# Differential attention: gate tiles spread over eighteen units instead of fourteen

**Profile.** The page is one execution under the profiler, slowest core; times in us unless marked ns, Lnnn a source line. Parts: engine busy times, 40 slices in busy tenths (PEclk is TensorE's granted clock), DMA queues, the critical chain, the costliest instruction groups (busy, mean ns, idle before and its releaser), DMA issues.

```text
span 2349.1 us, 32345 instructions
## 1 busy us (share of the span) xinstructions
PE 2306.0 (98%) x11370; PEld 1858.3 (79%) x11370; DVE 1264.6 (54%) x2670; ACT 994.4 (42%) x1665; POOL 1015.8 (43%) x908
## 2 busy tenths in 40 slices
PE   7999999999999999999999999999999999999998
PEld 4778878888888887887788888888888877788767
DVE  8675685743445367567676443315540163185684
ACT  7454455343433244544534444423142354333473
POOL 3452223454444453423145444445554434455472
PEclk9999999999999999999999999999999999999999
DMA  9632134323226344213442223223222221222210
GB/s 350 240 113 72 47 125 153 126 90 104 93 78 242 110 182 152 81 37 110 142 161 78 102 89 107 74 99 115 99 98 89 93 91 36 90 90 90 90 46 37
DMA packets 51846, 259.57 MB, mean 110 GB/s; under 512 B 6352, under 2 KB 16080, under 8 KB 26128
## 3 DMA queue, kind: packets, MB, share of 16 engines
q1 hardware_dynamic: 50576, 249.63, 30.6%
q0 software_dynamic: 1152, 8.39, 0.9%
HBM read 249.47 MB, written 7.34 MB: 109 GB/s over the span
## 4 chain that ended last, share of the span: by engine, by line
PE 80%; issue 10%; POOL 4%; DVE 3%; ACT 2%; DMA 1%; SPq 0%; POOLq 0%; DVEq 0%; ACTq 0%
PE bank L750 22%; PE bank L752 22%; PE bank L751 22%; POOL w_lo L603 4%; PE bank L1006 3%; PE bank L914 1%; PE bank L1011 1%; PE bank L1261 1%; PE bank L1048 1%; PE bank L903 1%; PE bank L889 1%; PE bank L1250 1%; DMA ada_early<-w_ada 1%; PE bank L1415 1%; PE bank L864 0%
## 5 line engine op out<-in xcount | busy, mean ns | idle before, releaser
L603 POOL TENSOR_TENSOR w_lo<-w_raw,w_hi 128x512 fp32r<-128x512 f32 (+2 forms) x732 | 878.3, 1232 | 1164.0 <-ACT w_hi L1467 778.9
L750 PE MATMUL bank<-h_hi,w_hi 128*128 128x512 f32 x1616 | 645.4, 399 | 2.8 <-POOL w_lo L647 2.0
L752 PE MATMUL bank<-h_hi,w_lo 128*128 128x512 f32 x1616 | 630.4, 390 | 0.0
L751 PE MATMUL bank<-h_lo,w_hi 128*128 128x512 f32 x1616 | 629.4, 389 | 0.0
L750 PEld LDWEIGHTS bank<-h_hi,w_hi 128*128 128x128 f32 x1616 | 303.8, 188 | 69.4 <-issue 8.3
L752 PEld LDWEIGHTS bank<-h_hi,w_lo 128*128 128x128 f32 x1616 | 303.3, 188 | 64.7
L751 PEld LDWEIGHTS bank<-h_lo,w_hi 128*128 128x128 f32 x1616 | 303.9, 188 | 58.9 <-issue 1.0
L1467 ACT ACTIVATE w_hi<-w_raw 128x2048 fp32r<-128x2048 f32 (+2 forms) x108 | 189.8, 1758 | 276.1 <-PE bank L752 255.2
L2376 DVE SCALAR_TENSOR_TENSOR cv<-bank,par,cv 128x511 f32<-128x511 f32 (+1 forms) x176 | 131.7, 749 | 213.5 <-ACT cv L1737 200.5
L1472 ACT ACTIVATE w_hi<-w_raw 128x2048 fp32r<-128x2048 f32 x68 | 129.9, 1910 | 125.5 <-PE bank L752 117.0
L1737 ACT ACTIVATE cv<-bank,par 128x512 f32<-128x512 f32 x88 | 68.3, 779 | 233.7 <-PE bank L752 232.0
(11 more groups left out here) (381 smaller groups left out, 3847.9 us busy)
## 6 DMA issues: line engine op xcount, KB each, us to landing
w_raw<-w_stream SPq DMA_DIRECT2D x150, 1024.0 KB, 4.9
w_raw<-w_down SPq DMA_DIRECT2D x32, 704.0 KB, 4.1
ada_mid<-w_ada SPq DMA_DIRECT2D x20, 1024.0 KB, 5.1
ada_last<-w_ada SPq DMA_DIRECT2D x12, 1024.0 KB, 4.8
ada_early<-w_ada POOLq DMA_DIRECT2D x8, 1024.0 KB, 15.7
ada_late<-w_ada SPq DMA_DIRECT2D x8, 1024.0 KB, 6.4
bias_in<-bias_scratch SPq DMA_DIRECT2D x16, 256.0 KB, 3.1
bias_in<-bias_scratch SPq DMA_DIRECT2D x16, 192.0 KB, 2.7
```

The costliest lines, as they stand in the source:

```text
L603: ins = nc.gpsimd.tensor_tensor(w_lo[r][:, part], w_raw[r][:, part], w_hi[r][:, part].bitcast(fp32), ALU.subtract)
L750: nc.tensor.matmul(out, w[0][:, cols], xh, start=first, stop=False)
L751: nc.tensor.matmul(out, w[0][:, cols], xl, start=False, stop=False)
L752: return nc.tensor.matmul(out, w[1][:, cols], xh, start=False, stop=last)
```

**Old kernel.**

- median of 3 runs: 2352.99 us (2351.89 to 2354.77)
- profiled execution: 2350.91 us, span 2349.1 us
- busy share of the span: PE / DVE / ACT / POOL: 98% / 54% / 42% / 43%
- granted TensorE clock over the span: 0.997
- PE busy in 10 us from 2220 / 2230 / 2240 / 2250 / 2260 / 2270 us: 10.00 / 10.00 / 8.50 / 9.54 / 8.21 / 9.46 us
- DVE busy in the same stretches: 4.23 / 5.09 / 7.23 / 9.69 / 8.34 / 8.02 us
- ACT busy in the same stretches: 4.36 / 6.59 / 6.81 / 8.15 / 8.00 / 8.42 us

**Reference program.**

```python
proj = h @ w_in_b[layer - N_A_LAYERS]
q = rope(proj[..., :DIFF_QK_WIDTH].reshape(b, s, DIFF_HEADS, 2, DIFF_HEAD_DIM))
gate = proj[..., DIFF_QK_WIDTH:]
o = diff_attention(q, k_shared, v_shared, lam)
o = rmsnorm(o, sub_norm_b[j]) * (1.0 - lambda_init)
o = o.reshape(b, s, DIFF_WIDTH).astype(x.dtype)
y = (o * jax.nn.silu(gate)) @ w_out_b[j]
...
# diff_attention, for one block of 128 queries and 8 heads
sc = jnp.einsum('bqhtd,bkhtd->bhtqk', q_i.astype(jnp.float32), kf) * scale
p = jax.nn.softmax(jnp.where(mask, sc, neg), axis=-1)
w = p[:, :, 0] - lam * p[:, :, 1]
return jnp.einsum('bhqk,bkhe->bqhe', w, vf)
```

**Modification.** The seven gate tiles that stand beside the units were spread at four steps a unit over units 0 to 13. Now units 0 to 11 have three steps, units 12 to 14 four, unit 15 two, and units 16 and 17 three. The first output turn (in unit 16) waits for the seventh tile's gate to be taken out of its bank instead of the eighth's; the first output step (in unit 20), which writes the eighth tile's bank, waits for that one. ScalarE's two copies of output weights move from turns 18 and 22 to 20 and 24.

```diff
-        BESIDE.append([[(1 + s // KD, s % KD) for s in range(4 * u, 4 * u + 4)] for u in range(14)])
+        BESIDE.append(beside([3] * 12 + [4] * 3 + [2, 3, 3], [(1 + s // KD, s % KD) for s in range(7 * KD)]))
...
+                if k == 0 and g == 0:
+                    pe.wait_ge(tile_evac, tdone(2, TILE2_OUTB - 1))
...
                 if i == 0 and c == 0:
-                    pe.wait_ge(tile_evac, tdone(2, TILE2_OUTB - 1))
+                    pe.wait_ge(tile_evac, tdone(2, TILE2_OUTB - 2))
...
-                if t in (18, 22):
-                    m = SLOT2_OUTB + (2 if t == 18 else 3)
+                if t in (20, 24):
+                    m = SLOT2_OUTB + (2 if t == 20 else 3)
...
-                    A_(wo[0 if t == 18 else 2][:, :], w_raw[n % 2][:, :], ACT.Copy).then_inc(w_hi_done, 1)
+                    A_(wo[0 if t == 20 else 2][:, :], w_raw[n % 2][:, :], ACT.Copy).then_inc(w_hi_done, 1)
```

**Effect.** About level: a run takes 0.33% more time than it did.

The changed kernel takes 2359.39 us (median of 8 runs) beside 2352.57 us for the kernel before, a ratio of 1.0033 with a 95% interval of 1.0024 to 1.0042: slower by 6.8 us, above the forecast range. The profiled execution took 2357.93 us. One of the eight runs of the kernel before took 4654.2 us and stays out of the ratio, which is not the plain quotient of the two medians (1.0029).

The account below looks back on a forecast made before the run. Behind unit 13 VectorE's and ScalarE's softmax sets the units, so only PE idle time can be won. Terms of 1.5 to 3, less 0.7, less 2.5, plus 1 us came close to zero: 2352.0 us, range 2348.0 to 2356.0.

Parts of the forecast that it names:

- The step that failed: Pool behind the last gate tile, now ending beside unit 17: one output slot's conversion moves with it, first yo_lo about 12 us later.
- The sum: Whole kernel: 1.5 to 3 us won, less 0.7, less 2.5, plus 1, called close to zero.
- Twelve gate steps taken out ahead of unit 14: Units 0 to 11: twelve steps of 0.69 us leave, so unit 14 starts about 8.2 us earlier.
- Units 14 to 17 stretched to 13.5 to 15 us: Units 14 to 17, from 8.4 us with about 3 us idle; unit 18 then starts only 1.5 to 3 us earlier.
- The 0.7 us taken off for the early units: Early units: with three steps a unit, ScalarE's weight conversions are less well covered, costing some 0.7 us.
- A stall at the first output step in unit 20: Unit 20: yo_lo ready about 12 us, TensorE there about 9.5 us behind unit 18's scores, so about 2.5 us stall.
- the 1.5 us net: Unit 20: the first output step's stall of about 2.5 us, with about 1 us returned by the moved weight copies.
- the weight copies hide in the stall: Units 20 and 24: output weights' copies moved there hide partly in the first output step's stall, returning about 1 us.
- The way to a slower time: First output step: stall reaches 6 us as low parts slow beside VectorE's work, softmax never recovers it: 2358 us; slower 0.10.
- faster by over 0.2%: Whole kernel: needs the first output step's stall absent and the idle in units 14 to 17 filled whole; chance 0.14.

**Why the prediction was wrong.**

The change made the kernel slower because it delays one weight conversion that a small Pool job stands behind. The sixth gate tile now ends beside unit 12 instead of unit 9; when it ends, ScalarE converts the first slot of output weights, so that conversion moves from turn 10 to turn 13. Pool subtracts that slot's low parts (6.70 us) and only then computes the head factors of query block 0 (2.2 us), which VectorE needs in turn 13, at a point that it now reaches 6.5 us earlier, while the slot comes 4.5 us later. In the kernel before, the factors were ready only 1.6 us ahead of VectorE; now VectorE stood 9.0 us for them, TensorE 6.6 us behind VectorE, and the products behind that wait ran at the lower clock. With the head factors alone put ahead of the slot in Pool's order, the changed kernel took 1.0004 of the time before instead of 1.0033; with that conversion alone made three turns late in the kernel before, it took 1.0033. That is the whole loss, from both sides.

- **The step that failed** is the one that said what moves along with the gate tiles. The prediction followed the last gate tile alone: its end, "and with it moves the conversion of an output slot", the second one. Two output slots follow the end of gate tiles, and the first follows the sixth tile, which moved by three units as well. What stands behind that slot on Pool was not looked up. The sum therefore lacked a term of about 8.4 us: from unit 14's scores to unit 18's the changed kernel took 23.0 us, and 14.6 us with the head factors put ahead. Of the 8.4 us, 6.6 are the wait; six products at 0.43 instead of 0.23 us are another 1.2, and the rest lies in slower transposes, value products and scores beside them.
- **Twelve gate steps taken out ahead of unit 14, which comes 8.2 us earlier by that:** right, 8.0 us (42.3 instead of 50.3 us behind unit 0's scores).
- **Units 14 to 17 stretched to 13.5 to 15 us:** right for the spread without the missed stall, 14.6 us with the head factors put ahead; unit 18 then came 1.7 us earlier than before, where 1.5 to 3 less 0.7 was forecast. The 0.7 us taken off for the early units was too much: of the 8.2 us, about 0.2 us was lost there.
- **A stall at the first output step in unit 20, about 2.5 us:** right in place and cause, mis-sized: 4.6 us. Pool's side came out as forecast, with the first low parts of the product's input ready 11.9 us behind unit 18's scores where 12 was said; but TensorE stood at that step 7.3 us behind them, not 9.5 us. The 9.5 us were read from the kernel before and hold a wait of 1.70 us behind a copy of output weights on ScalarE, a copy that the change itself moves two turns later. With the head factors put ahead and this stall still whole, the kernel took 1.0004 of the time before, level within the interval, as the sum had it; that is partly luck, as the stall was nearly twice its term. In the traces this kernel ends 1.0 us behind the one before, counted from unit 0's scores (154.4 and 153.4 us). The price of the stall is larger than the 1.5 us net that the sum gave: with it and the waits that it turned into all taken away by Pool's order, and one weight copy moved by two turns, the kernel took 0.998 of the time before, and its end came 3.7 us earlier, counted in the same way, than with the stall (150.7 and 154.4 us). That the weight copies hide in the stall and return about 1 us, no run shows by itself.
- **The way to a slower time** was given as this second stall growing to 6 us, with 2358 us. The time came near (2359.39 us) by chance, as the mechanism is another: the stall stayed at 4.6 us, and it alone was not enough for a loss that could be measured.
- **That faster by over 0.2% would need the stall to be absent and the idle filled whole:** half borne out. With Pool's order mended at three places and one weight copy two turns later, no long stall was left and the kernel took 2347.07 us beside 2352.05 us, a gain of 0.2%, though TensorE still waited 10.4 us in all for PD. The spread was sound, the orders on Pool that it met were not; how much of the 0.2% is the spread's and how much the later copies', no run separates.
- **Two loose figures changed nothing:** the units take about 109 us (2196 to 2305 us), not 105, and the terms of the sum come to between 0.7 us slower and 0.8 us faster, so that 2352.0 us, 1.0 us below the 2352.99 us before, lies just outside them.

That Pool holds a ready job behind an unready one is seen in the traces: put ahead of the slot's low parts, the head factors ran 33.2 us behind unit 0's scores, left behind them 48.1 us. The Trainium skill says as much in "PSUM — Partial Sum Buffer", section "Engine vs sequencer instructions": the queues of ScalarE, VectorE and GpSimdE are strictly first in, first out. By that rule a late slot delays all that is written behind it, and the trace agrees, with 14.9 us for a job of 2.2 us.

**What to carry to other kernels.**

When a change moves the moment at which a buffer comes free, list every transfer and conversion that hangs on any of the moved ends, not only the last, and then all that is written behind each of them on its engine. A small job with early inputs that another engine waits for belongs ahead of a large job with a late input; the line to look for is a long wait of an engine for a queue whose own timeline shows it busy with something else. Taking away one such stall may only hand it to the next job in that order, so read the waits again before pricing it.

**What the runs showed of the hardware.**

A stall of TensorE cost more than its length. Before the 6.6 us wait the products were 0.23 us apart, behind it 0.43 us, and the granted clock was 0.68 in that stretch of 10 us, a mixture of its two levels, 1.2 and 2.4 GHz. Read in stretches of 1 us, it was still 1.00 as the wait began, fell within the wait, stood at 0.50 from 2244 to 2250 us and was 1.00 again from 2251 us, behind six slow products. In the 10 us behind the 4.6 us stall, before the first output step, it was 0.78. With Pool's order mended at three places no wait of TensorE was over 1.2 us and the clock was 1.00 in each stretch of 10 us from 2240 to 2310 us. "TensorE: Matmul & The Clock Gate" in the Trainium skill, Part 1, lists 1.2 GHz as the state of the gated clock when the engine has been idle and 2.4 GHz when it has been busy; the trace agrees, with 0.50 beside 1.00 and a spacing of 0.43 us beside 0.23.

Pool's sixteen low parts of one slot took from 6.70 us, in the changed kernel's stretch where VectorE stood still, to 8.67 us, in the kernel with Pool's order mended at three places, where VectorE was busy 8.74 of the 10 us around. That VectorE's activity slows Pool is only argued from this; no run isolates it.
